# Spreading a tile's attention finalize and output-projection tail over the next tile's score units

**Profile.** How to read it: one execution, slowest core, us unless ns; L and a number is a source line. 1 busy time by engine, 2 the same in 40 slices (tenths; PEclk the granted TensorE clock), 3 DMA queues, 4 the chain that set the end, 5 groups by cost and what they waited for, 6 DMA issues and landing times.

```text
span 1633.8 us, 20807 instructions; the slowest of 8 cores (1624.0 to 1633.8 us)
## 1 busy us (share of the span) xinstructions
PE 1354.9 (83%) x7754; PEld 673.4 (41%) x7754; DVE 455.6 (28%) x781; ACT 461.2 (28%) x855; POOL 114.9 (7%) x132
## 2 busy tenths in 40 slices
PE   0689989859688478998973999996888873999997
PEld 0334444434355243444432444443445542444443
DVE  1311212241455331221222122132413553112222
ACT  3211111322277521111132111113217764111111
POOL 1101100000000110111000011000000001011000
PEclk9999989979799789998995999998998995899999
DMA  9996770285700499657247466500250009776211
GB/s 197 153 153 67 78 101 16 60 128 65 103 1 1 64 154 156 79 78 102 95 129 126 52 78 78 78 0 0 35 78 6 1 1 124 103 76 74 23 42 62
DMA packets 141866, 123.39 MB, mean 76 GB/s; under 512 B 2866, under 2 KB 126023, under 8 KB 141512
## 3 DMA queue, kind: packets, MB, share of 16 engines
q0 software_dynamic: 136192, 101.72, 48.2%
q1 hardware_dynamic: 5576, 20.34, 3.6%
HBM read 215.37 MB, written 8.39 MB: 137 GB/s over the span
## 4 chain that ended last, share of the span: by engine, by line
PE 73%; DMA 10%; ACT 8%; DVE 6%; issue 3%; DVEq 0%; ACTq 0%; POOL 0%; POOLq 0%; SPq 0%
PE psall L521 19%; PE psall L496 17%; PE psall L499 17%; PE psall L562 6%; DMA RING<-w_ada 5%; DMA RING<-w_up 4%; PE psall L385 2%; PE psall L419 2%; PE psall L748 2%; PE psall L743 2%; PE psall L595 2%; DVE XH L792 2%; ACT SG L798 1%; ACT HT L426 1%; ACT SG L439 1%
## 5 line engine op out<-in xcount | busy, mean ns | idle before, releaser
L496 PE MATMUL psall<-HT,RING 128*128 128x512 bf16 x1408 | 340.7, 386 | 17.3 <-DMA RING<-w_up 15.0
L499 PE MATMUL psall<-HT,RING 128*128 128x512 bf16 x1408 | 334.3, 380 | 0.0
L521 PE MATMUL psall<-R 128*128 128x512 bf16 x1408 | 307.6, 382 | 0.0
L506 DVE TENSOR_TENSOR R<-SG,psall 128x512 bf16<-128x512 f32 x176 | 121.0, 688 | 518.3 <-ACT SG L504 518.3
L504 ACT ACTIVATE SG<-psall 128x512 f32<-128x512 f32 x176 | 105.1, 597 | 505.2 <-PE psall L499 505.1
L496 PEld LDWEIGHTS psall<-HT,RING 128*128 128x128 bf16 x1408 | 139.3, 99 | 188.2 <-issue 26.9
L499 PEld LDWEIGHTS psall<-HT,RING 128*128 128x128 bf16 x1408 | 138.5, 98 | 168.7 <-issue 4.5
L521 PEld LDWEIGHTS psall<-R 128*128 128x128 bf16 x1408 | 138.5, 98 | 168.1 <-issue 4.0
L439 ACT ACTIVATE SG<-psall 128x1024 bf16<-128x1024 f32 x48 | 48.9, 1019 | 278.8 <-PE psall L521 257.4
L419 PE MATMUL psall<-IDENTB,XH 128*128 128x128 bf16 x384 | 43.7, 301 | 81.9 <-DVE XH L411 62.4
L562 PE MATMUL psall<-HT,RING 128*128 128x512 bf16 x416 | 90.8, 379 | 2.5 <-ACT HT L426 2.5
(11 more groups left out here) (107 smaller groups left out, 1001.9 us busy)
## 6 DMA issues: line engine op xcount, KB each, us to landing
RING<-w_gate POOLq DMA_DIRECT2D x44, 512.0 KB, 8.8
RING<-w_up POOLq DMA_DIRECT2D x44, 512.0 KB, 10.8
R<-w_down POOLq DMA_DIRECT2D x8, 2816.0 KB, 39.3
RING<-w_ada POOLq DMA_DIRECT2D x18, 1024.0 KB, 14.5
X<-x SPq DMA_DIRECT2D x16, 512.0 KB, 9.8
RING<-w_in POOLq DMA_DIRECT2D x8, 1024.0 KB, 10.5
out<-X SPq DMA_DIRECT2D x16, 512.0 KB, 2.7
RING<-w_out POOLq DMA_DIRECT2D x4, 1024.0 KB, 10.6
```

The source lines that it names most:

```text
L496: ins = e.matmul(PS[bG][:], lhsT=RING[:, slot, k, jj * 128:(jj + 1) * 128], rhs=HT[:, k, tb * 512:(tb + 1) * 512], start=(k == 0), stop=(k ...
L499: ins = e.matmul(PS[bU][:], lhsT=RING[:, slot, k, 256 + jj * 128:256 + (jj + 1) * 128], rhs=HT[:, k, tb * 512:(tb + 1) * 512], start=(k == ...
L506: S.op('dve', (lambda e, bU=bU, sgi=sgi, j=j, tb=tb: e.tensor_tensor(out=AT[:, j, tb * 512:(tb + 1) * 512], in0=SG[:, sgi, :], in1=PS[bU][ ...
L521: ins = e.matmul(PS[bk][:], lhsT=AT[:, j, t * 128:(t + 1) * 128], rhs=WD[:, j, hh * 512:(hh + 1) * 512], start=(j == 0), stop=(j == NJ - 1))
```

**Timings so far.**

- time, median of 3 runs: 1636.05 us (1635.38 to 1638.77)
- the profiled execution's own time: 1635.38 us
- its span, slowest core (cores: 1624.0 to 1633.8): 1633.8 us
- PE busy: 1354.9 us (83%)
- ACT busy: 461.2 us (28%)
- DVE busy: 455.6 us (28%)
- mean granted TensorE clock, by core: 0.916 to 0.923
- L754 ACT exponentials of mixer B, 140: 80.2 us, mean 597 ns
- L843 PE output projection, 256: 65.2 us, mean 400 ns

**Task.**

```python
D_MODEL, SEQ, CHUNK, HEAD_DIM, D_FF = 1024, 2048, 64, 64, 2816
H_A, KV_A, WINDOW_A = 8, 2, 128      # mixer A: GQA, own chunk and 2 back, sinks, ALiBi
H_B, BACK_B = 8, 8                   # mixer B: own chunk and 8 back, learned relative bias

def hybrid_mixer(h, w_in, b_in, sinks_a, rel_bias_b, g_grp_a, g_grp_b, w_out, b_out):
    proj = h @ w_in + b_in
    qa, ka, va, qb, kb, vb = jnp.split(proj, SPLITS, axis=-1)
    ...
    oa = band_attention(qa, ka_band, va_band, bias_a, band_valid(n, BACK_A),
                        sinks_a.reshape(KV_A, G_A)).reshape(b, s, QA)
    ob = band_attention(qb, kb_band, vb_band, bias_b, band_valid(n, BACK_B), None).reshape(b, s, QB)
    y = jnp.concatenate([rms_norm(oa, g_grp_a), rms_norm(ob, g_grp_b)], axis=-1)
    return y @ w_out + b_out

def sandwich(x, y_fn, g_pre, g_post, shift, scale, gate, weight):
    h = rms_norm(x, g_pre) * (1.0 + scale[:, None, :]) + shift[:, None, :]
    y = rms_norm(y_fn(h), g_post)
    return x + weight * gate[:, None, :] * y
```

**Modification.**

`finalize` is cut into four pieces (`fin_A` to `fin_D`) and `tail_b` into three (`tailb_pe`, `tailb_p1`, `tailb_p2`). `post_tile(m)` issues only `fin_A(m)` and the matmuls `tailb_pe(m - 1)` at once; the other pieces and `tail_a(m)` go into a list with a delay counted in score units, and `unit_done` issues what is due. What is left in the list at the next `post_tile`, or after the last tile, is issued then. The operations themselves are the same.

```diff
--- before.py
+++ after.py
@@ -663,10 +663,32 @@
             while len(pending) > keep:
                 pending.pop(0)()
 
+        chain = []
+        gu = [0]
+
+        def sched(delay, th):
+            chain.append((gu[0] + delay, th))
+
+        def run_due():
+            while chain and chain[0][0] <= gu[0]:
+                chain.pop(0)[1]()
+
+        def flush():
+            while chain:
+                chain.pop(0)[1]()
+
         def post_tile(m):
-            finalize(m)
+            flush()
+            fin_A(m)
             if m >= 1:
-                tail_b(m - 1)
+                tailb_pe(m - 1)
+            sched(2, lambda: fin_B(m))
+            sched(4, lambda: fin_C(m))
+            sched(5, lambda: fin_D(m))
+            if m >= 1:
+                sched(6, lambda: tailb_p1(m - 1))
+                sched(8, lambda: tailb_p2(m - 1))
+            sched(9, lambda: tail_a(m))
 
         def pads(m):
             qb_ = m % 2
@@ -693,8 +715,8 @@
 
             def unit_done():
                 ucnt[0] += 1
-                if m >= 1 and ucnt[0] == max(1, nunits - 3):
-                    tail_a(m - 1)
+                gu[0] += 1
+                run_due()
             for kv in range(2):
                 for ko in koffsA:
                     ka, kb, va, vb, kk = kv_src(m, ko)
@@ -771,7 +793,12 @@
                     drain(DSKEW)
             defer(lambda: post_tile(m))
 
+        FS = {}
+
         def finalize(m):
+            fin_A(m); fin_B(m); fin_C(m); fin_D(m)
+
+        def fin_A(m):
             yb = m % 2
             c = newst(16)
             stk = lambda c0, n: [("st", c0 + i) for i in range(n)]
@@ -793,11 +820,18 @@
                     out=dst, in0=ov[:, :, 0:64],
                     in1=ST[:, c2 + i0:c2 + i0 + nh].unsqueeze(2).broadcast_to([128, nh, 64]), op=ALU.mult)),
                     reads=[ps_key(bk_)] + stk(c2 + i0, nh), writes=[("xh", yb)])
+
+        def fin_B(m):
+            yb = m % 2
             c3 = newst(2)
+            FS[m] = {"c3": c3}
             for grp in range(2):
                 S.op('act', (lambda e, grp=grp: e.activation(out=JNK[:, 0:512], in_=XH[:, yb, grp * 512:(grp + 1) * 512],
                                                              func=AF.Square, accum_out=ST[:, c3 + grp:c3 + grp + 1])),
                      reads=[("xh", yb)], writes=[("sg", 0), ("st", c3 + grp)])
+
+        def fin_C(m):
+            c3 = FS[m]["c3"]
             c4 = newst(2)
             S.op('act', lambda e: e.activation(out=ST[:, c4:c4 + 2], in_=ST[:, c3:c3 + 2], func=AF.Ln,
                                                bias=EPSC[:, 0:1], scale=1.0 / 512),
@@ -805,6 +839,11 @@
             c5 = newst(2)
             S.op('act', lambda e: e.activation(out=ST[:, c5:c5 + 2], in_=ST[:, c4:c4 + 2], func=AF.Exp, scale=-0.5),
                  reads=[("st", c4), ("st", c4 + 1)], writes=[("st", c5), ("st", c5 + 1)])
+            FS[m]["c5"] = c5
+
+        def fin_D(m):
+            yb = m % 2
+            c5 = FS[m]["c5"]
             for grp in range(2):
                 S.op('dve', (lambda e, grp=grp: e.tensor_scalar(out=YB[:, grp * 512:(grp + 1) * 512],
                                                                 in0=XH[:, yb, grp * 512:(grp + 1) * 512],
@@ -834,6 +873,11 @@
                 reads=[ps_key(6), ("colb",)], writes=[("HT", m, kk) for kk in range(8)])
 
         def tail_b(m):
+            tailb_pe(m)
+            tailb_p1(m)
+            tailb_p2(m)
+
+        def tailb_pe(m):
             for hh in range(2):
                 idx = plan[("wout", hh)]
                 slot = idx % NSLOT
@@ -846,14 +890,38 @@
                                     start=False, stop=True)
                 S.op('pe', fn2, reads=ring_keys(idx) + [("HT", m, k) for k in range(8)] + [("ones",), ("bhi",), ("blo",)],
                      writes=[ps_key(6 + hh)])
-            postnorm_residual(m, 6, 7, False, hf, lnexp=True)
+
+        TS = {}
+
+        def tailb_p1(m):
+            c = newst(1)
+            S.op('act', lambda e: e.activation(out=JNK.rearrange("p (a b) -> p a b", a=2), in_=PSALL[:, 6:8, :],
+                                               func=AF.Square, accum_out=ST[:, c:c + 1]),
+                 reads=[ps_key(6), ps_key(7)], writes=[("sg", 0), ("st", c)])
+            c2 = newst(1)
+            c3 = newst(1)
+            S.op('act', lambda e: e.activation(out=ST[:, c2:c2 + 1], in_=ST[:, c:c + 1], func=AF.Ln,
+                                               bias=EPSC[:, 0:1], scale=1.0 / D),
+                 reads=[("st", c), ("epsc",)], writes=[("st", c2)])
+            S.op('act', lambda e: e.activation(out=ST[:, c3:c3 + 1], in_=ST[:, c2:c2 + 1], func=AF.Exp, scale=-0.5),
+                 reads=[("st", c2)], writes=[("st", c3)])
+            TS[m] = c3
+
+        def tailb_p2(m):
+            c3 = TS[m]
+            xb = m % 2
+            S.op('dve', lambda e: e.scalar_tensor_tensor(
+                out=XH[:, xb, :].rearrange("p (a b) -> p a b", a=2), in0=PSALL[:, 6:8, :], scalar=ST[:, c3:c3 + 1],
+                in1=GG[:].rearrange("p (a b) -> p a b", a=2), op0=ALU.mult, op1=ALU.mult),
+                reads=[ps_key(6), ps_key(7), ("st", c3), ("gg", 0), ("gg", 1)], writes=[("xh", xb)])
+            S.op('dve', lambda e: e.tensor_tensor(out=X[:, m, :], in0=X[:, m, :], in1=XH[:, xb, :], op=ALU.add),
+                 reads=[("X", m), ("xh", xb)], writes=[("X", m)])
 
         for m in range(TPH):
-            if KMIX >= 2:
-                att(m)
+            att(m)
         drain(0)
-        if KMIX >= 4:
-            tail(TPH - 1)
+        flush()
+        tail_b(TPH - 1)
         ring_release(plan[("wout", 0)])
         ring_release(plan[("wout", 1)])
         if hf == 0:
```

**Forecast.** ScalarE was taken to bound the attention tiles: 31 us lost at twelve out-projection boundaries (order plus bank 6), less 7 us saved at first boundaries, about +24 us. Predicted 1660 us, range 1646 to 1678; slower 0.90.

**After the run.** The kernel now needs 1.6% more time.

The kernel after takes 1669.31 us (median; before, timed beside it, 1638.77 us). The ratio is 1.0155, 95% interval 1.011 to 1.0199: slower by 1.6%, or about 25 us of 1636. In some executions the clock of one die is lower; those are left out of every ratio here, but the ratio above comes out only with three executions of the kernel before at 1657 to 1659 us counted in, and against its other eight at 1635 to 1639 us the kernel after, at 1667 to 1671 us, is slower by 31 us, 1.9%.

The account below looks back on a forecast made before the run.

Parts of the forecast that it names:

- The order of ScalarE's work: Boundaries with an out-projection: statistics moved among the exponentials cost 3.82 us, an earlier third exponential returns 1.91, net +1.9 us each.
- the earlier third exponential: Under the output projection: with only the out-projection behind the boundary, ScalarE's third exponential starts 1.91 us earlier.
- 12 boundaries: Tile boundaries that have an out-projection, six in each half; 12 x 1.9 + 12 x 1.0 = 35 us at most.
- no gap: Between the exponentials, which follow each other every 0.58 us, ScalarE was said to have no gap for 3.82 us of statistics.
- Bank 6: At the transposes: they wait for the late post-norm, estimated as 1.0 us of new ScalarE idle time a boundary.
- the discount of a third: In the sum, the bank 6 term was taken at two thirds, making 31 us instead of 35 at most.
- Steady period: Each of twelve out-projection boundaries: 1.9 us from ScalarE's order plus two thirds of 1.0 us from bank 6.
- First boundaries: First boundary of each half, without out-projection: the 3.7 us wait for VectorE's results goes, 7 us saved in all.
- upper end: Top of the predicted range, 1678 us, allowing for a granted TensorE clock that falls in the new gaps.
- The other side: Between boundaries TensorE sets the pace, moved work is hidden, 27 us saved, 1609 us; faster by over 0.2% given 0.06.
- The rival in the other direction: At the transposes, raised for the follow-ups: bank 6 alone causes the loss, through TensorE's 18.5 us idle in the second half.

**Why the prediction was right.**

The forecast was 1660 us, slower by 24 us, and the kernel became slower by about 25 us by the ratio and 31 us by the medians. The main cause is the order of ScalarE's work. A tile's 2.1 us of group-norm statistics (two squares, Ln, Exp) used to run while TensorE did the output projection and gave ScalarE no scores; the change puts them among the exponentials, where ScalarE has little slack, and leaves ScalarE idle for 3.72 us under the output projection. The second cause is that the transposes, which write PSUM bank 6, wait for the post-norm that reads it, and the change made that late. Together they lengthen a full tile, from one output projection to the next, from 14.27 to 16.55 us.

- **The order of ScalarE's work.** Forecast: ScalarE sets the pace of a tile, 3.82 us of delayed statistics cost their whole length, and the earlier third exponential gives 1.91 us back, +1.9 us at each of 12 boundaries. The mechanism is shown. With the group-norm statistics alone put back at once the period fell by 1.50 us (16.55 to 15.05), and by 1.50 us again in the kernel whose transposes come two units later (15.57 to 14.07). With the two squares cut by 0.74 us in all, the period lost 0.74 us where they stood among the exponentials and 0.11 us where they stood under the output projection. The size was too large: with the transposes two units later, so that only the order of ScalarE's work is left of the change, the period is 15.57 us, 1.30 us above before. The profile of the two tiles shows where the rest went. ScalarE is idle for 15.57 - 10.67 = 4.90 us there and was for 14.27 - 11.19 = 3.08 us before: 1.82 us more, near the forecast. But the same instructions took 0.52 us less of ScalarE's time. Behind statistics two exponentials stand 0.47 us apart (a pair 1.07 us, one alone 0.60 us), in the run of seven before 0.58 us. So "no gap" was not quite true: in a long run the exponentials do not follow each other as closely as they can, and part of the moved work was paid out of that.
- **Bank 6.** Forecast: the transposes wait for a late post-norm and ScalarE idles 1.0 us more a boundary, two thirds of it counted. Measured: TensorE waits 2.34 us, ScalarE 1.41 us, and moving the transposes two units later shortened the period by 0.98 us. The estimate was right without the discount of a third.
- **Steady period.** The forecast had 1.9 + 0.67 = 2.6 us a boundary, measured 2.28 us: two errors of size, in opposite directions. 12 x 2.28 = 27 us.
- **First boundaries.** Forecast: 3.7 us saved in each half, 7 us in all. From the first score to the first output projection it was 17.4 and 25.0 us before and 14.9 and 22.3 us after (medians of the cores), 5 us saved in all, and not all of that is VectorE's wait. In the second half, from the reading of the first tile's sums to that of the second's, 14.98 us became 11.23 us on the slowest cores, but the granted clock there was 0.77 before and 1.00 after; on six cores of the kernel before the same stretch took 14.1 to 14.4 us.
- **What the sum left out.** 27 - 5 = 22 us, and the attention stages grew by 31 us. The rest is mostly the granted clock. Behind the first output projection of a half, up to the seventh, no core of the kernel before spent time at the lower level; after, the cores spent 20 us there (median, both halves). A full tile that meets 3.4 us of it takes 17.9 instead of 16.55 us, 1.35 us more; by that an estimate for 20 us is 8 us. The first short tile of the first half adds 1 us to the average tile (12.2 to 15.4 us, and 15.3 us without any time at the lower level on three cores of the kernel with the later transposes). 22 + 8 + 1 = 31 us. The forecast had only widened its upper end for the clock, so it is in part luck that 24 us came as near as it did. No run isolates what the clock alone costs.
- **The other side.** The strongest way to a faster kernel was that TensorE sets the pace between boundaries and the moved work is hidden, 1609 us. That falls with the squares: a TensorE-bound stretch would not have shortened by all of ScalarE's 0.74 us. The rival in the other direction, that bank 6 alone explains the loss because TensorE's idle time in front of the transposes (18.5 and 14.1 us in the two halves) is as large as the loss, falls too: with the transposes two units later that wait is gone from the steady tiles, and the kernel is still 0.75% slower than before (0.55 to 0.95%). With the post-norm alone put back at once it is gone as well, and the kernel took 1647.25 us, 0.51% more than before, with a period of 15.23 us.
- **Nothing to win.** With the statistics under the output projection, the transposes late enough, and only the post-norm delayed, the kernel cannot be told from the one before (1.0008, 0.9995 to 1.002), with a period of 14.07 against 14.27 us.

Over the whole of a full tile neither engine is filled: before, TensorE is busy 12.48 and ScalarE 11.19 of 14.27 us; after, 12.84 and 10.65 of 16.55 us. The tile is a stretch in which ScalarE waits for TensorE's output projection and one in which TensorE waits for ScalarE, in turn, and the change took work out of the first and put it into the second.

The Trainium skill, page "PSUM — Partial Sum Buffer", section "Engine vs sequencer instructions", says that ScalarE works its queue strictly first in, first out. The trace agrees: in the kernel after, scores written by 1276.49 us wait behind two delayed squares until 1277.96 us. The Trainium skill, page "Perfetto Trace Analysis", section "Optimization Strategy", says that interleaving stages with different busiest engines may help; here such an interleaving cost 1.6% by the ratio, since the stretch in which ScalarE was free (3.72 us a tile) gave up its ScalarE work to the one in which ScalarE had little slack.

**What to carry to other kernels.**

Before work is spread "evenly", find for each engine the stretch in which it waits for another engine anyway. Here 0.74 us of work placed there cost 0.11 us, and among the exponentials 0.74 us. An engine that is busy 27 to 28% of the whole run can be the limit of one stretch, so this is read from the timeline of that stretch; a good test is to shorten the disputed instruction and see what the period does. When the last reader of a PSUM bank is delayed, the next writer of the bank has to be moved with it. And a total can hide what a timeline shows: putting the group-norm statistics back took 1.50 us off a tile, but the kernel gained only 0.6%.

**What the runs showed of the hardware.**

The granted clock fell behind some waits and stayed up behind others of the same length. With the group-norm statistics put back at once, TensorE waits 2.29 us at the transposes of two neighbouring tiles; behind the first the clock went to its lower level for 3.4 us, behind the second it did not. That edit made the period without such a fall shorter (16.55 to 15.05 us) and left the wait nearly as it was (2.34 and 2.29 us), yet in the second half the time at the lower level rose from 17 to 32 us (medians of the cores), and most boundaries took 16.4 to 16.7 us. With the first boundaries, 2.5 and 2.9 us longer, that is why 1.50 us a tile came to only 0.6% of the kernel (1669.31 to 1658.82 us). With the transposes moved, which removes the wait, the second half had 10 and 13 us at the lower level (statistics delayed and at once).
